# Group norm, output mixing, layer norm and the routing of the first token tile in one program of an encoder layer

## The diff under test

`finish_rwkv`, `mix_and_norm` and `retrieve_experts` become one program, `mix_and_retrieve`. The group norm goes by pairs of token tiles (256 tokens, all four head pairs at once): the two scan outputs are summed and centred by matmuls with the matrix `ident - ones / 64` that accumulate in PSUM, ScalarE squares them from PSUM, takes Ln with the epsilon as bias and Exp, and VectorE does three operations for a pair. The group norm's scale and shift are moved into `prepare_chunks`, which gives slot 0 = g * scale and slot 8 = (bonus + shift) * g: the shift costs one more VectorE operation for each of its four passes, behind ScalarE's gate copy, and the scale rides on that copy. The output mixing reads `mixT` directly, by halves of 512 columns; `w_out` is loaded into `more` at the start of the program, beside the group norm. Tile 0's layer-normed rows stay in `ahead`; the others are stored to `hidden`. The query weights are laid out by head on the host and loaded by head into `feat` once the group norm has finished. The routing of tile 0's heads is written out in straight code between the mixing of tiles 2 to 7: on TensorE a score, a query and a turn between the halves of a tile, on VectorE one head's choice behind the layer norm of each tile from tile 3 on, the last three heads behind tile 7. GpSimd's gathers wait until all 16 halves are multiplied. The loop over the 8 tiles is kept.

```diff
-                act.copy(slot(0, hp), ps[:, 4 * HALF:6 * HALF]).then_inc(g_out, 1)
+                act.activation(slot(0, hp), ps[:, 4 * HALF:6 * HALF], ACT.Copy, scale=par[:, LNG:LNG + 1]
+                               ).then_inc(g_out, 1)
...
-                dve.scalar_tensor_tensor(v, ps[:, 2 * HALF:4 * HALF], 0.5, v, ALU.mult, ALU.mult
+                link(dve.scalar_tensor_tensor(v, ps[:, 2 * HALF:4 * HALF], 0.5, v, ALU.mult, ALU.mult))
+                dve.wait_ge(g_out, seen(hp + 1))
+                dve.scalar_tensor_tensor(v, v, par[:, LNB:LNB + 1], ps[:, 4 * HALF:6 * HALF], ALU.add, ALU.mult
...
-def finish_rwkv(nc, ps, feat, mixT, consts, params):
...
-def mix_and_norm(nc, ps, mixT, consts, x, w_out, ln, attended, hidden, prefetch):
...
-def retrieve_experts(nc, ps, mixT, consts, hidden, wq, ky, wq_in, uv, ln, out):
...
+def mix_and_retrieve(nc, ps, feat, mixT, consts, attended, x, w_out, ln1, hidden, wq_in_heads, keys, uv, ln, out):
...
+    PAIR = 2 * P
+    PAIRS = TT // 2
...
+        slots = feat[:].rearrange("p (f t) -> p f t", t=SEQ)
+        wq = feat[:].rearrange("p (e k c) -> p e k c", e=PH, k=KT)
+        ky = sb("ky", [P, 2 * PH, NK])
+        centre = sb("centre", [P, P])
+        eps = sb("eps", [P, 1])
...
+        w = more[:].rearrange("p s c -> p (s c)").rearrange("p (k c) -> p k c", c=D)
...
+        squares = (hc, t)
+        roots = (diag[:].rearrange("p j c -> p (j c)"), gate[:])
+        stage_in = [ahead] + [xt[(i - 1) % 3] for i in range(1, TT)]
...
+            pool.wait_ge(product, seen(2 * TT))
...
+            sp.dma_start(mixT[:, 0:4, :], attended).then_inc(mix_in, 16)
+            sp.dma_start(w, w_out).then_inc(w_in, 16)
+            for i in range(4):
+                sp.dma_start(stage_in[i][:], x[i * P:(i + 1) * P, :]).then_inc(x_in[i], 16)
+            for k in range(2):
+                sp.dma_start(g_b1[k][:], ln1[k].partition_broadcast(P)).then_inc(ln1_in, 16)
+            sp.dma_start(ky[:], keys).then_inc(ky_in, 16)
             for k in range(2):
                 sp.dma_start(g_b[k][:], ln[k].partition_broadcast(P)).then_inc(ln_in, 16)
+            sp.wait_ge(finished, seen(PAIRS))
+            for e in range(PH):
+                sp.dma_start(wq[:, e], wq_in_heads[e]).then_inc(wq_in[e], 16)
+            for i in range(1, TT):
+                sp.wait_ge(mix_normed, seen(i + 1))
+                sp.dma_start(hidden[i * P:(i + 1) * P, :], stage_in[i][:]).then_inc(set_down[i], 16)
+                if i + 3 < TT:
+                    sp.wait_ge(set_down[i], seen(16))
+                    sp.dma_start(stage_in[i + 3][:], x[(i + 3) * P:(i + 4) * P, :]).then_inc(x_in[i + 3], 16)
+            for i in range(TT - 3, TT):
+                sp.wait_ge(set_down[i], seen(16))
...
+            def centre_pair(j):
+                if j >= 2:
+                    pe.wait_ge(finished, seen(j - 1))
+                for m in range(2):
+                    into = ps[:, (4 + 2 * (j % 2) + m) * HALF:(5 + 2 * (j % 2) + m) * HALF]
+                    for of, start in ((slots, True), (mixT, False)):
+                        last = pe.matmul(into, centre[:], of[:, 4 + 2 * m:6 + 2 * m, j * PAIR:(j + 1) * PAIR],
+                                         start=start, stop=not start)
+                last.then_inc(centred, 1)
+            def var_pair(j):
+                pe.wait_ge(squared, seen(j + 1))
+                if j:
+                    pe.wait_ge(logged, seen(j))
+                for m in range(2):
+                    last = pe.matmul(ps[:, (2 + m) * HALF:(3 + m) * HALF], ones[:],
+                                     squares[j % 2][:, m * HALF:(m + 1) * HALF], start=True, stop=True)
+                last.then_inc(var_made, 1)
+            def mix_half(i, n):
+                if i:
+                    pe.wait_ge(mixed, seen(2 * i - 1 + n))
+                for k in range(KT):
+                    last = pe.matmul(ps[:, n * HALF:(n + 1) * HALF], mixT[:, k, i * P:(i + 1) * P],
+                                     w[:, k, n * HALF:(n + 1) * HALF], start=(k == 0), stop=(k == KT - 1))
+                last.then_inc(product, 1)
...
+            centre_pair(0)
+            centre_pair(1)
+            var_pair(0)
+            centre_pair(2)
+            var_pair(1)
+            centre_pair(3)
+            var_pair(2)
+            pe.wait_ge(w_in, seen(16))
+            pe.wait_ge(mix_in, seen(16))
+            pe.wait_ge(finished, seen(1))
+            mix_half(0, 0)
+            var_pair(3)
+            mix_half(0, 1)
+            for n in range(2):
+                mix_half(1, n)
             turn_hidden(0)
+            pe.wait_ge(ky_in, seen(16))
+            for i in range(2, TT):
+                e = i - 2
+                if i % 2 == 0:
+                    pe.wait_ge(finished, seen(i // 2 + 1))
+                mix_half(i, 0)
+                if e:
+                    score(0, e - 1)
+                pe.wait_ge(wq_in[e], seen(16))
+                query(0, e)
+                mix_half(i, 1)
+                turn_query(0, e)
+            for e in range(PH - 2, PH):
+                score(0, e - 1)
+                pe.wait_ge(wq_in[e], seen(16))
+                query(0, e)
+                turn_query(0, e)
+            score(0, PH - 1)
+            pe.wait_ge(ready, seen(2))
             tiles(pe, head, before, after)
...
+            def square_pair(j):
+                act.wait_ge(centred, seen(j + 1))
+                if j >= 2:
+                    act.wait_ge(var_made, seen(j - 1))
+                bank = 4 + 2 * (j % 2)
+                act.activation(squares[j % 2][:], ps[:, bank * HALF:(bank + 2) * HALF], ACT.Square
+                               ).then_inc(squared, 1)
+            def root_pair(j):
+                act.wait_ge(var_made, seen(j + 1))
+                if j >= 2:
+                    act.wait_ge(finished, seen(j - 1))
+                act.activation(roots[j % 2], ps[:, 2 * HALF:4 * HALF], ACT.Ln, bias=eps[:], scale=1.0 / HD
+                               ).then_inc(logged, 1)
+                act.wait_ge(logged, seen(j + 1))
+                act.activation(roots[j % 2], roots[j % 2], ACT.Exp, scale=-0.5).then_inc(rooted, 1)
+            act.wait_ge(const_made, seen(2))
+            square_pair(0)
+            square_pair(1)
+            root_pair(0)
+            square_pair(2)
+            root_pair(1)
+            square_pair(3)
+            root_pair(2)
+            root_pair(3)
+            for i in range(2):
+                mix_norm.on_scalar(act, i)
             keep_hidden(0)
+            for i in range(2, TT):
+                e = i - 2
+                if e:
+                    keep_scores(0, e - 1)
+                keep_query(0, e)
+                keep_turned(0, e)
+                mix_norm.on_scalar(act, i)
+            for e in range(PH - 2, PH):
+                keep_scores(0, e - 1)
+                keep_query(0, e)
+                keep_turned(0, e)
+            keep_scores(0, PH - 1)
+            after(None, 0)
             tiles(act, head, before, after)
...
+            def finish_pair(j):
+                n = [0]
+                def link(ins):
+                    n[0] += 1
+                    ins.then_inc(fin_links, 1)
+                    dve.wait_ge(fin_links, seen(2 * j + n[0]))
+                bank, toks = 4 + 2 * (j % 2), slice(j * PAIR, (j + 1) * PAIR)
+                y = roots[j % 2].rearrange("p (h t) -> p h t", t=PAIR)
+                dve.wait_ge(rooted, seen(j + 1))
+                link(dve.tensor_tensor(y, ps[:, bank * HALF:(bank + 2) * HALF].rearrange("p (h t) -> p h t", t=PAIR),
+                                       y, ALU.mult))
+                link(dve.tensor_tensor(y, y, slots[:, 0:4, toks], ALU.mult))
+                dve.tensor_tensor(mixT[:, 4:8, toks], y, slots[:, 8:12, toks], ALU.add).then_inc(finished, 1)
+            def add_half(i, h):
+                dve.wait_ge(product, seen(2 * i + h + 1))
+                cols = slice(h * HALF, (h + 1) * HALF)
+                dve.scalar_tensor_tensor(stage_in[i][:, cols], stage_in[i][:, cols], ALPHA, ps[:, cols],
+                                         ALU.mult, ALU.add).then_inc(mixed, 1)
+            def norm_tile(i):
+                n = [0]
+                def link(ins):
+                    n[0] += 1
+                    ins.then_inc(mix_links, 1)
+                    dve.wait_ge(mix_links, seen(Norm.LINKS * i + n[0]))
+                dve.wait_ge(mixed, seen(2 * i + 2))
+                last = mix_norm.on_vector(dve, link, stage_in[i], *g_b1, i)
+                if i:
+                    last.then_inc(mix_normed, 1)
+                else:
+                    last.then_inc(h_in, 16)
+                    dve.sem_inc(mix_normed, 1)
+            def choose_head(e):
+                choose_sides(0, e)
+                choose_rest(0, e)
+                choose_pairs(0, e)
+                choose_rows(0, e)
```

(153 more changed lines are left out.)

## The computation

```python
# SEQ = D_MODEL = 1024, 8 RWKV heads of 64, PEER: 8 heads, 128 keys a side, top 16
y = wkv7_scan(... forward ...) + wkv7_scan(... backward ...)      # per token and head
mu = jnp.mean(y, -1, keepdims=True)
var = jnp.mean(jnp.square(y - mu), -1, keepdims=True)
y = ((y - mu) * lax.rsqrt(var + RWKV_GN_EPS)).reshape(b, s, RWKV_WIDTH)
y = y * lnx_g + lnx_b
bonus = jnp.sum(rh * k_mean * r_k, -1, keepdims=True) * vh
y_rwkv = (y + bonus.reshape(b, s, RWKV_WIDTH)) * g
mix = jnp.concatenate([y_attn, y_rwkv], -1) @ w_out
h = layer_norm(DEEPNORM_ALPHA * h + mix, ln1_g, ln1_b)
q = (h @ wq).reshape(t, PEER_HEADS, 2, PEER_HALF)
sc = jnp.einsum('thpc,hpnc->thpn', q, keys)
s1, i1 = lax.top_k(sc[:, :, 0], 16); s2, i2 = lax.top_k(sc[:, :, 1], 16)
cs, ci = lax.top_k((s1[..., :, None] + s2[..., None, :]).reshape(t, 8, 256), 16)
idx = take_along_axis(i1, ci // 16) * 128 + take_along_axis(i2, ci % 16)
gate = softmax(cs)
f = sum over the 128 picks of gate * gelu(h . u[idx]) * v[idx]
h = layer_norm(DEEPNORM_ALPHA * h + f, ln2_g, ln2_b)
```

## Where the time went without the edit

| what | value |
|---|---|
| median of 3 runs | 4586.59 us (4585.13 to 4590.18) |
| profiled execution, its own time | 4588.39 us |
| its span in the trace | 4586.7 us |
| mean granted TensorE clock | 0.923 of full speed |
| busy: PE, DVE, ACT, POOL | 78%, 56%, 28%, 31% of the span |
| first instruction of `finish_rwkv` (fr) | 1602.84 us |
| first instruction of `mix_and_norm` (mx) | 1662.05 us |
| last piece of `mix_and_norm` (store issued) | 1799.06 us |
| first instruction of `retrieve_experts` (ex) | 1807.78 us |
| tile 0's experts begin (`ex_hc` copied) | 1916.24 us |
| end of the span | 4586.7 us |

### Profiler output for the unedited kernel

One profiled execution on the slowest core, in us unless ns is written; L12 is line 12 of the kernel. 1 busy time (PEld: TensorE's weight loads), 2 busy tenths in 40 slices (PEclk: granted clock), 3 DMA queues, 4 the chain that ended last, 5 costly groups with the idle time before them and its releaser, 6 DMA issues.

```text
span 4586.7 us, 51115 instructions
## 1 busy us (share of the span) xinstructions
PE 3556.9 (78%) x13420; PEld 2058.0 (45%) x13420; DVE 2561.9 (56%) x5459; ACT 1298.3 (28%) x3630; POOL 1399.5 (31%) x1253
## 2 busy tenths in 40 slices
PE   8976422899999857588788788888788788788776
PEld 3434311899999823333333333333333333333222
DVE  2225553444444334666666676677666666666544
ACT  0004432222323211133333333333333333333322
POOL 0000001000000000155455455455455455455454
PEclk9987765899999778799999999999999999999999
DMA  1110023111111041399999999999999999999998
GB/s 74 37 41 10 22 97 110 49 41 32 48 32 32 1 183 51 140 422 422 370 422 422 375 422 422 372 422 422 372 422 422 371 422 422 372 422 422 399 422 335
DMA packets 266836, 1180.39 MB, mean 257 GB/s; under 512 B 89009, under 2 KB 126513, under 8 KB 134449
## 3 DMA queue, kind: packets, MB, share of 16 engines
q0 software_dynamic: 148608, 1078.00, 56.7%
q1 hardware_dynamic: 118192, 101.96, 7.0%
HBM read 1148.41 MB, written 31.46 MB: 257 GB/s over the span
## 4 chain that ended last, share of the span: by engine, by line
DVE 18%; DMA 17%; PE 11%; issue 10%; ACT 2%; POOL 2%; DVEq 1%; ACTq 0%; POOLq 0%; SPq 0%
DMA mixT<-in_uv,ex_picks 12%; PE ps L1399 8%; DVE ex_more L1581 5%; DMA ex_more<-in_uv,ex_picks 4%; PE ps L1350 3%; DVE mixT L1581 3%; POOL mixT L1305 1%; DVE ex_hot L1556 1%; DVE ex_hot L1559 1%; DVE ex_row L1561 1%; DVE ex_i L1525 1%; DVE ex_sc L1519 1%; DMA ex_ahead<-hidden 1%; DVE ex_at L1525 1%; DVE ex_at L1513 1%
## 5 line engine op out<-in xcount | busy, mean ns | idle before, releaser
L1399 PE MATMUL ps<-mixT,ex_diag 128*128 128x512 f32 x2048 | 947.6, 606 | 224.6 <-ACT ex_diag L1466 224.4
L1399 PE MATMUL ps<-ex_more,ex_diag 128*128 128x512 f32 x2048 | 936.4, 600 | 211.9 <-ACT ex_diag L1466 211.9
L1305 POOL DMA_INDIRECT mixT<-in_uv,ex_picks x512 | 649.1, 1268 | 848.4 <-PE ps L1399 770.5
L1581 DVE CUSTOM_DVE_ANT_0 mixT<-mixT,ex_hc 128x1024 f32<-128x1024 f32 x512 | 617.6, 1224 | 420.3 <-DMA mixT<-in_uv,ex_picks 392.6
L1581 DVE CUSTOM_DVE_ANT_0 ex_more<-ex_more,ex_hc 128x1024 f32<-128x1024 f32 x512 | 616.9, 1225 | 341.2 <-DMA ex_more<-in_uv,ex_picks 320.3
L1305 POOL DMA_INDIRECT ex_more<-in_uv,ex_picks x512 | 614.4, 1200 | 546.7 <-PE ps L1399 411.1
L1399 PEld LDWEIGHTS ps<-mixT,ex_diag 128*128 128x128 f32 x2048 | 377.7, 191 | 737.6 <-issue 375.6
L1399 PEld LDWEIGHTS ps<-ex_more,ex_diag 128*128 128x128 f32 x2048 | 368.6, 190 | 697.2 <-issue 368.3
L1458 ACT ACTIVATE ex_act_z<-ex_z 128x2 f32<-128x2 f32 x512 | 104.1, 203 | 1405.0 <-DVE ex_z L1581 1404.9
L1466 ACT ACTIVATE ex_diag<-ident,ex_wt 128x128 f32<-128x128 f32 x1024 | 346.9, 386 | 0.0
L150 PE MATMUL ps<-xT,pr_w 128*128 128x512 f32 x640 | 277.8, 597 | 18.8 <-DMA pr_w<-in_w_tiles 18.8
(11 more groups left out here) (250 smaller groups left out, 3822.1 us busy)
## 6 DMA issues: line engine op xcount, KB each, us to landing
chunks<-pc_st SPq DMA_DIRECT2D x16, 1280.0 KB, 6.7
rc_dia<-chunks SPq DMA_DIRECT2D x256, 64.0 KB, 2.4
rc_stk<-chunks SPq DMA_DIRECT2D x32, 384.0 KB, 3.7
pr_w<-in_w_tiles SPq DMA_DIRECT2D x20, 512.0 KB, 3.2
wq_s<-in_wq SPq DMA_DIRECT2D x4, 2048.0 KB, 28.2
mixT<-in_uv,ex_picks POOLq DMA_INDIRECT x512, 12.1
ex_more<-in_uv,ex_picks POOLq DMA_INDIRECT x512, 12.1
xT<-in_x_t SPq DMA_DIRECT2D x2, 2048.0 KB, 9.5
```

Source lines behind the costliest of these rows:

```text
L1305: pool.indirect_dma_start(out=slot[j], out_offset=None, in_=uv, in_offset=bass.IndirectOffsetOnAxis(ap=picks[b][:, j:j + 1], axis=0),).the ...
L1399: last = pe.matmul(ps[:, m * HALF:(m + 1) * HALF], diag[:, j, :], slot[j][:, D + m * HALF:D + (m + 1) * HALF], start=False, stop=False)
L1581: dve.tensor_tensor_reduce(slot[j][:, 0:D], slot[j][:, 0:D], hc[:], 1.0, 0.0, ALU.mult, ALU.add, z[:, j:j + 1]).then_inc(dotted, 1)
```

## Expected

Where the change acts, a serial order, not an engine, was taken to bound the kernel. 4586.6 - 74 (stretch to tile 0's experts) + 5.5 (preparation), loop unchanged, gave 4518 us, between 4503 and 4537 us.

## On the chip

New time over old: 0.9838, so faster.

| | before | after |
|---|---|---|
| median | 4588.39 us (4 runs) | 4514.00 us (4510.29 to 4517.05, 4 runs) |
| ratio | | 0.9838, 95% interval 0.9820 to 0.9855 |
| span of the profiled execution | 4586.7 us | 4508.5 us |
| first instruction of the part changed | 1602.84 | 1604.83 |
| first mixing product | 1679.82 | 1646.81 |

The kernel is 74 us faster by the medians, 78.2 us by the two traces. The traces differ almost wholly in one stretch, from the first instruction of the part changed to the experts of tile 0: 313.4 us before, 230.7 us after, so 82.7 us less. The part begins 2.0 us later in the trace after, and what follows is 2.5 us longer.

A forecast was written before the change was run, and what follows sets the result against it.

The forecast's parts named there:

- 74 us less up to the experts of tile 0: From the group norm's first instruction to tile 0's experts: 239 us in place of 313.4 us.
- Its main mechanism: Between group norm and tile 0's experts a serial order, not an engine, binds the kernel; the new stretch saves 74 us.
- The first mixing product 42 us into the program: Pairwise group norm: a chain through TensorE, ScalarE and VectorE, 42 us ahead of the first mixing half, w_out loaded under it.
- Tile 3 mixed at 108 us: Mixing: tiles 0 to 3, with two queries and the last variance between them, take about 66 us, to 108 us.
- From there VectorE sets the pace: After tile 3's mixing: five tiles, each a 6.9 us layer norm and an 11.5 us choice on VectorE, 92 us.
- TensorE for nearly idle in the old routing: Old routing, 108.5 us from 1807.78 us on: TensorE and ScalarE nearly idle.
- Three last choices 34.5 us: Tile 0's routing, behind the five tiles with a choice each: three more heads take 34.5 us.
- Gate sums and a longer program start about 4 us: Merged program: the gate sums and a longer program start together add about 4 us to the stretch.
- the 239 us forecast: Whole stretch from the group norm's first instruction to tile 0's experts: 239 us in place of 313.4 us.
- The added operation lies on the chain, 5.5 us: Preparation: the extra operation lies on its chain, four times 1.23 us and its issue, about 5.5 us more.
- The loop unchanged: Loop over the tiles, 2670.5 us behind 1916.24 us: keeps its order and gathers, no change expected.
- The slower kernel that the forecast feared: Loop suffers from the query weights' new places and merged program, over 9 us per tile: about 4600 us; slower: chance 0.04.

The follow-up runs named there:

- the five other merged kernels: Changed kernel with: tile 0's routing behind mixing, 4533.43 us; w_out loaded late, 4534.33; all overlaps undone, 4558.24; added preparation operation left out, 4515.35; done four times, 4522.85.

## Review

### Why the prediction was right, and where a step missed

The forecast was 4518 us, from 74 us less up to the experts of tile 0, 5.5 us more in the preparation, and an unchanged loop behind. Its main mechanism held; one step, the added operation, was wrong, and several terms were off in both directions, so that the closeness of the sum is in part luck. The time came out at 4514.0 us (0.9838 of before, interval 0.9820 to 0.9855).

**The main cause.** Behind the scans the old kernel ran group norm, a weight load, mixing with the layer norm, and the routing of the first tile one after another. The merged program needs 230.7 us for it instead of 313.4 us. 45 of these 83 us are overlap. With the mixing and the load of w_out behind the whole group norm, and the routing behind the last layer norm, but in one program, the stretch took 275.9 us and the kernel 4558.2 us. The other 37.5 us stay when all overlaps are undone, and belong to the merge with its rewritten group norm. Rows of the timeline before show where they were lost (the end of the group norm, the load of w_out, the end of the last layer norm):

```profile
1658.07 1.22 DVE L1069 TENSOR_TENSOR mixT<-fr_y,feat 128x1024 f32 x1
...
1662.45 0.43 SPq L1123 DMA_DIRECT2D mx_w<-in_w_out  x1
...
1797.54 1.22 DVE L1094 TENSOR_TENSOR mx_t<-mx_t,mx_b 128x1024 f32<-128x1024 f32 x1
```

Between the last layer norm and the first choice the old kernel had 9.0 us to the next program's first instruction (1798.8 to 1807.78 us) and then 16.1 us to load tile 0 again and make its first scores (to 1823.85 us), together 25.1 us. The merged one has the first scores ready when the norm ends: with all overlaps undone VectorE goes from one to the other at 1791.6 us. Between group norm and mixing 20.5 us (1659.3 to 1679.8 us) became 12.3 us: w_out is asked for at once instead of 3.2 us later, and the load took 12.2 us instead of 17.3 us; what shortened it was not tried. The choices with the gate sums, 92.4 us before, took 88.9 us. These three are 36.8 of the 37.5 us; the small rest was not looked into.

**The first mixing product 42 us into the program: right.** It came at 42.0 us (before: 77.0 us). With w_out loaded only behind three of the four pairs it came at 63.7 us and the kernel took 4534.3 us, 20 us more, so the early load is on the path that sets the end. That the size fits to a tenth is luck: the 42 us were put, not added up from rows.

**Tile 3 mixed at 108 us: right.** It was mixed 107 us into the program (1711.9 us).

**From there VectorE sets the pace: half right.** The forecast had five steps of 18.4 us, each a layer norm and a choice. The steps took 17.9 us to 18.1 us, the adds and the layer norm about 7.1 us and the choice 10.8 us (1718.38 to 1729.15 us). But VectorE does not set it alone. TensorE needs nearly the same for a tile: two halves of 6.87 us, a query of 3.46 us, a score and a turn make 17.86 us. The chain of waits changes between the two:

```profile
1712.29 6.87 PE ps L1196 x16
...
1729.97 0.70 DVE ex_xt L1557
...
1748.20 7.11 PE ps L1196 x16
...
1766.29 6.87 PE ps L1196 x16
...
1783.96 0.70 DVE ex_xt L1557
```

From 1712.3 to 1784.0 us it runs through TensorE for three tiles and through VectorE for one, and from then on through VectorE. The forecast took TensorE for nearly idle in the old routing. But it was busy for 49.3 of the 108.4 us of that routing (ScalarE for 13.0 us), and six of the eight queries went between the halves. With the routing of tile 0 behind all mixed tiles the kernel took 4533.4 us, 19 us more: the interleaving hides four choices of 11 us and adds 24.5 us to the mixing. Whoever took the whole fall from the first mixing product to the experts (236.4 to 188.7 us) for its work would be wrong by more than double.

**Three last choices 34.5 us: too long.** They took 32.9 us (1801.0 to 1833.9 us). The forecast divided the 92.4 us of the old routing by eight, but these also hold the gate sums, 1.5 us (1914.7 to 1916.2 us), which it then counted once more. Without them a choice was 11.4 us, in the merged program 10.8 to 11.2 us. A rest of about 0.4 us a choice stays unexplained: there they stand in straight code, and whether this does it was not tried.

**Gate sums and a longer program start about 4 us: too small.** The gate sums took 1.6 us. From the last VectorE operation of the scans to the merged program's first DMA are 9.5 us (1595.3 to 1604.83 us), to the old group norm's 4.0 us (1598.9 to 1602.84 us): 5.5 us more, which lie ahead of the stretch as it is measured here. In the trace the program begins only 2.0 us later, because the scans ended 3.6 us earlier: they began 1.4 us earlier and took 827.5 us instead of 829.7 us. That is their own spread and no effect of the change: their code is the same, and in the five other merged kernels they took 827.5 to 831.6 us.

The stretch fell short of the 239 us forecast by 8 us. Of these about 1 us came by the mixing of tile 3, 3 us in the five steps, 1.6 us in the three choices, and 2.4 us because the sums stood there without a start.

**The added operation lies on the chain, 5.5 us: wrong.** It cost nothing that the trace shows: 171.0 us over three passes with it, 171.0 us with it left out, 171.4 us before, and behind the last pass the next program began 8.4 us after the same operation in all three. It ended about 2 us before the load of the low-rank weights landed, and TensorE's next pass waits for that load. Done four times, it became the one that ended this wait, and each wait grew by 2.0 to 2.3 us; the three passes were 3.5 us longer, as TensorE ran the same products behind and ahead of it at a higher granted clock. The prediction put the operation on the chain from its duration and place alone; what the next pass waits for was not read.

**The loop unchanged: nearly.** 2673.0 us against 2670.5 us, 0.1%; in the five other merged kernels it was 2673.4 to 2675.7 us. The slower kernel that the forecast feared needed more than 9 us in each of the 8 tiles (8 x 9 us on 4518 us are 4590 us, not 4600); it was 0.3 us a tile. Whether the new places of the query weights cost these 2.5 us was not tried.

Summed for the trace: 5.5 us that never came and a stretch 8.3 us shorter than forecast, less 2.0 us of later start and 2.5 us of loop, is 9.3 us under the forecast of 4518 us, and the span is 4508.5 us. The median of four runs lies 3.7 us over the profiled one (4510.29 us), so against the median the forecast was off by only 4 us.

### What to carry to other kernels

Where small programs follow each other, first draw the chain across their borders: a program start, a load that is only asked for behind it and a trip of fresh data through memory were worth nearly as much here (37.5 us) as the overlap of engines (45 us). Interleaving two serial chains is worth the shorter of them less what it adds to the longer: take the price on both engines, not the length of what is hidden. And before an added operation is put on the chain, read what ends the next wait: an engine idle ahead of an operation doesn't tell whether the load or the operation comes last.

### What the runs showed of the hardware

The group norm by pairs is no faster in itself. From its first product to its last VectorE operation it took 54.1 us with all overlaps undone, the two wide passes before 52.8 us (1606.46 to 1659.29 us). Its chain goes back and forth between engines, and ScalarE loads a table for Ln and one for Exp in each of four pairs, eight loads in place of four. The timeline on ScalarE after:

```profile
1615.44 1.28 ACT L1390 ACT_TABLE_LOAD   x1
1616.73 1.11 ACT L1390 ACTIVATE ex_diag<-ps,ex_eps 128x1024 f32<-128x1024 f32 x1
1617.87 1.28 ACT L1393 ACT_TABLE_LOAD   x1
1619.16 1.06 ACT L1393 ACTIVATE ex_diag<-ex_diag 128x1024 f32<-128x1024 f32 x1
```

A change of table costs 1.3 us between two operations here (1617.84 to 1619.16 us). The Trainium skill, "ScalarE: Activation LUTs", What ACT_TABLE_LOAD costs, gives about 1283 ns for the load and about 1380 ns for a drain with it, 2.66 us for each switch. The load agrees; the drain does not show in these rows, and the measured 1.3 us decide.

The same instructions of TensorE took different times with the granted clock. The first query of the old routing took 6.32 us for its 16 instructions at a mean granted clock of 0.58; TensorE had been idle for 19.7 us and, behind a short group of 1.9 us, for another 1.3 us. Between the mixing halves of the merged program, where TensorE was always at work and the clock was full, a query took 3.62 us.

The start of a program is no constant. From the last VectorE operation of one program to the first DMA of the next it was 2.8 us for the old mixing (1659.29 to 1662.05 us), 4.0 us for the old group norm, and 9.5 us for the merged program in all its forms; whether its larger number of semaphores or its longer code does that stays open.
